# Depthwise convolution as four 32-channel column tiles on a time-shifted copy, in an eight-core decoder layer

### Which function is being tuned?

```python
u = ga.astype(f32) * jax.nn.sigmoid(gb.astype(f32))              # GLU, (B,T,1024)
ucat = jnp.concatenate([conv_buf.astype(f32), u], axis=1)        # 30 earlier rows ahead
c = lax.conv_general_dilated(ucat, conv_w..., feature_group_count=B_WIDTH) + conv_b
new_buf = ucat[:, -(CONV_W - 1):]
cg = c.reshape(B, T, B_GROUPS, B_WIDTH // B_GROUPS)              # 8 groups of 128 channels
mu = jnp.mean(cg, axis=-1, keepdims=True)
var = jnp.mean(jnp.square(cg - mu), axis=-1, keepdims=True)
cn = ((cg - mu) * lax.rsqrt(var + EPS)).reshape(B, T, B_WIDTH) * gn_g + gn_b
o_b = jax.nn.silu(cn)
h = h + jnp.concatenate([o_a, o_b], axis=-1).astype(h.dtype) @ w_out
```

### What does the change do?

u is copied by 16 DMAs for each group into a buffer of four blocks, one for each 32 channels of the group: partition 32r + c of block q holds channel 32q + c, shifted by r time steps. One matmul with a 128x32 matrix then sums four taps of 32 channels, and eight of them, at steps of four time columns, all 31 taps (the 32nd is zero). The four blocks write to partitions 32q to 32q + 31 of the same PSUM bank, in turn, so that a half group has 32 matmuls of 512 columns. The weights no longer hold the mean: the convolution is rounded to bf16 with its bias, a matmul with -1/128 gives minus the mean, VectorE adds it to an fp32 copy, and the square, variance, Ln, Exp, multiply and Silu follow, each on one half. u has two buffers instead of three, and the projections inside the loop use two PSUM banks instead of three. Besides, at the start of the kernel the token tiles have five buffers for the first nine loads instead of three, with other gates on them; the copy of the samples' old convolution rows (1.9 MB, DRAM to DRAM) moves from the loop's first pass into the FFN; some small buffers and banks move.

```diff
-V_LB0, V_LB1, V_HG, V_CB, V_GNG, V_GNB, V_GMIX, V_GFFN, V_GFIN, V_CW = 0, 8, 16, 24, 32, 40, 48, 64, 80, 96
-C_ID, C_MASK, C_RM, C_IND, C_IDC = 0, 128, 256, 768, 832
+V_LB0, V_LB1, V_HG, V_CB, V_GNG, V_GNB, V_GMIX, V_GFFN, V_GFIN, V_WT, V_W30 = 0, 8, 16, 24, 32, 40, 48, 64, 80, 96, 352
+C_ID, C_MASK, C_RM, C_IND, C_IDC, C_M32 = 0, 128, 256, 768, 832, 960
...
         def prep(i, row, n, dst3, dreg, t0, on_act, extra=None, after=()):
-            x = xin[i % 3]
+            x = xinp[i % 5] if i < 9 else xin[i % 3]
+            kx = "xin%d" % (i % 5) if i < 9 else "xim%d" % (i % 3)
             xb = xnb[i % 2]
             ne = n
-            dma("sp", x.f[0:n, :], xall[row:row + n, :], wr=[x.r], key="xin%d" % (i % 3), nb=n * 8192,
...
-        gate = [None, 0, 0, 1, 1, 2, 2, 2, 2]
+        gate = [None, None, None, None, 0, 0, 1, 1, 1]
...
-        ub_ = [T(50024 + i * 535, 535) for i in range(3)]
-        tb_ = [T(51629 + i * 360, 360) for i in range(3)]
-        u46 = T(52709, 368)
-        Dg_ = [T(33640, 1984), T(35624, 1984)]
-        rS = T(37608, 128)
-        csq = T(22808, 512)
-        cr = T(23320, 1024)
-        tail = T(24344, 512)
+        US_ = [T(33640, 2104), T(50024, 2104)]
+        ub_ = [T(35744, 535), T(36279, 535)]
+        Wc_ = [T(36814, 512)]
+        u46 = T(37326, 368)
+        tb_ = [T(52128, 360), T(52488, 360)]
+        csB = T(52848, 256)
+        cs_ = [csA, csB]
+        cy = T(22808, 1024)
+        cr = T(23832, 1024)
         cS = T(24856, 128)
         cSq = T(24984, 64)
+        rS = T(52128, 128)
+        tail_ = [T(23832, 512), T(35744, 512)]
...
+        def conv_shift(g):
+            u = ub_[g % 2]
+            US = US_[g % 2]
+            US3 = US.b.rearrange("p (s t) -> p s t", t=1052)
+
+            def shifts(e, sem):
+                for r in range(4):
+                    for q in range(4):
+                        e.dma_start(out=US3[32 * r:32 * r + 32, q, :],
+                                    in_=u.b[32 * q:32 * q + 32, r:r + 1052]).then_inc(sem, 16)
+            op("sp", shifts, [u.r], [US.r], cost=3.0, key="us%d" % (g % 2), nb=.6e6, ndma=16)
+
         def build_diag(g):
-            Dg = Dg_[g % 2]
-            for (ja, jb) in ((0, 16), (16, 31)):
-                op("dve", lambda e, ja=ja, jb=jb: e.tensor_tensor(
-                    out=Dg.b.rearrange("p (j c) -> p j c", c=128)[:, ja:jb, :],
-                    in0=idcb.b.unsqueeze(1).to_broadcast([128, jb - ja, 128]),
-                    in1=cwh.f[:, g * 31 + ja:g * 31 + jb].unsqueeze(2).to_broadcast([128, jb - ja, 128]),
-                    op=ALU.mult), [idcb.r, cwh.r], [Dg.s(ja)], cost=2.2)
+            Wc = Wc_[0]
+            op("dve", lambda e: e.tensor_tensor(
+                out=Wc.b.rearrange("p (j c) -> p j c", c=32),
+                in0=mask32.unsqueeze(1).to_broadcast([128, 32, 32]),
+                in1=vcol(V_WT + g * 32, 32).unsqueeze(2).to_broadcast([128, 32, 32]), op=ALU.mult),
+                [cst.r, vec.r], [Wc.r], cost=1.3)
 
         def conv_back(g):
-            u, Dg = ub_[g % 3], Dg_[g % 2]
-            D3 = Dg.b.rearrange("p (j c) -> p j c", c=128)
+            US, Wc = US_[g % 2], Wc_[0]
+            US3 = US.b.rearrange("p (s t) -> p s t", t=1052)
+            W3 = Wc.b.rearrange("p (s d c) -> p s d c", d=8, c=32)
             b0 = CPAIR[g % 2]
             for hf in range(2):
+                cs = cs_[hf]
+                sb = (2, 7)[hf]
+                sl = slice(hf * 512, hf * 512 + 512)
+
                 def cv(e, hf=hf):
                     ins = None
-                    for j in range(31):
-                        ins = e.matmul(ps(b0 + hf), D3[:, j, :], u.b[:, hf * 512 + j:hf * 512 + j + 512],
-                                       start=(j == 0), stop=(j == 30))
+                    for d in range(8):
+                        for q in range(4):
+                            ins = e.matmul(ps(b0 + hf)[32 * q:32 * q + 32, :], W3[:, q, d, :],
+                                           US3[:, q, hf * 512 + 4 * d:hf * 512 + 4 * d + 512], start=(d == 0),
+                                           stop=(d == 7))
                     return ins
-                op("pe", cv, [Dg.r, u.r], px=[b0 + hf], cost=cpe(512, 31))
-                op("act", lambda e, hf=hf: e.activation(
-                    out=csq.b[:, hf * 512:hf * 512 + 512], in_=ps(b0 + hf), func=AF.Square, bias=cbc.f[:, g:g + 1]),
-                    [cbc.r], [csq.s(hf)], px=[b0 + hf], cost=cact(512))
-                op("pe", lambda e, hf=hf: e.matmul(ps(7), onesb.b, csq.b[:, hf * 512:hf * 512 + 512],
-                                                   start=True, stop=True), [csq.s(hf), onesb.r], px=[7], cost=.25)
-                op("act", lambda e, hf=hf: e.activation(out=cr.f[:, hf * 512:hf * 512 + 512], in_=ps(7), func=AF.Ln,
-                                                        bias=EPS), [], [cr.s(hf)], px=[7], cost=cact(512), aset=2)
-            op("act", lambda e: e.activation(out=cr.f, in_=cr.f, func=AF.Exp, scale=-0.5), [cr.r], [cr.r],
-               cost=cact(1024), aset=2)
-            op("dve", lambda e: e.scalar_tensor_tensor(
-                out=cr.f, in0=ps(b0, 2), scalar=cbc.f[:, g:g + 1], in1=cr.f, op0=ALU.add, op1=ALU.mult),
-                [cr.r, cbc.r], [cr.r], px=[b0, b0 + 1], cost=1.2)
-            op("act", lambda e: e.activation(out=mix3[:, 8 + g, 0:1024], in_=cr.f, func=AF.Silu, scale=vcol(V_GNG + g),
-                                             bias=vcol(V_GNB + g)), [cr.r, vec.r], [mixT.s(8 + g)], cost=1.1, aset=1)
+                op("pe", cv, [Wc.r, US.r], px=[b0 + hf], cost=2.4)
+                op("act", lambda e, hf=hf, cs=cs: e.activation(out=cs.b, in_=ps(b0 + hf), func=AF.Identity,
+                                                              bias=vcol(V_CB + g)), [vec.r], [cs.r], px=[b0 + hf],
+                   cost=cact(512))
+                op("dve", lambda e, hf=hf, sl=sl: e.tensor_scalar(out=cy.f[:, sl], in0=ps(b0 + hf), scalar1=vcol(V_CB + g),
+                                                                 scalar2=None, op0=ALU.add), [vec.r], [cy.s(hf)],
+                   px=[b0 + hf], cost=.7)
+                op("pe", lambda e, cs=cs, sb=sb: e.matmul(ps(sb), onesn.b, cs.b, start=True, stop=True), [cs.r, onesn.r],
+                   px=[sb], cost=.25)
+                op("dve", lambda e, sl=sl, sb=sb: e.tensor_tensor(out=cy.f[:, sl], in0=ps(sb), in1=cy.f[:, sl], op=ALU.add),
+                   [cy.s(hf)], [cy.s(hf)], px=[sb], cost=.7)
+                op("act", lambda e, cs=cs, sl=sl: e.activation(out=cs.b, in_=cy.f[:, sl], func=AF.Square),
+                   [cy.s(hf)], [cs.r], cost=cact(512))
+                op("pe", lambda e, cs=cs, sb=sb: e.matmul(ps(sb), onesb.b, cs.b, start=True, stop=True), [cs.r, onesb.r],
+                   px=[sb], cost=.25)
+                op("act", lambda e, sl=sl, sb=sb: e.activation(out=cr.f[:, sl], in_=ps(sb), func=AF.Ln, bias=EPS), [],
+                   [cr.s(hf)], px=[sb], cost=cact(512), aset=2)
+                op("act", lambda e, sl=sl: e.activation(out=cr.f[:, sl], in_=cr.f[:, sl], func=AF.Exp, scale=-0.5),
+                   [cr.s(hf)], [cr.s(hf)], cost=cact(512), aset=2)
+                op("dve", lambda e, sl=sl: e.tensor_tensor(out=cy.f[:, sl], in0=cy.f[:, sl], in1=cr.f[:, sl],
+                                                           op=ALU.mult), [cy.s(hf), cr.s(hf)], [cy.s(hf)], cost=.6)
+                op("act", lambda e, sl=sl: e.activation(out=mix3[:, 8 + g, sl], in_=cy.f[:, sl], func=AF.Silu,
+                                                        scale=vcol(V_GNG + g), bias=vcol(V_GNB + g)),
+                   [cy.s(hf), vec.r], [mixT.s(8 + g)], cost=cact(512), aset=1)
 
...
+                if g < 2:
+                    conv_shift(g)
...
         for g in range(8):
             if True:
                 conv_back(g)
+                if g + 1 < 8:
+                    build_diag(g + 1)
                 if g + 2 < 8:
-                    build_diag(g + 2)
+                    conv_shift(g + 2)
                 if g + 3 < 8:
-                    for _ in fronts([g + 3], HB):
+                    for _ in fronts([g + 3], [0, 1]):
                         pass
-                if g == 0:
-                    scn_op = P.ops[-1]
-                    dma("sp", scn_d[:, 0:29, :], sc[:, 1:30, :], key="scn_copy", nb=1.9e6, wr=[P.named("scn")],
-                        after=[scn_op])
...
+            if fp == 8:
+                dma("sp", scn_d[:, 0:29, :], sc[:, 1:30, :], key="scn_copy", nb=1.9e6, wr=[P.named("scn")],
+                    after=[P.ops[-1]])
...
+    cst[:, C_M32:C_M32 + 32] = 0.5 * np.tile(eye[0:32, 0:32], (4, 1))
...
-    vecT[:, V_CW:V_CW + 248] = cw.reshape(31, 8, 128).transpose(2, 1, 0).reshape(128, 248)
+    cwp = np.concatenate([cw, np.zeros((1, 1024), f32)], axis=0)
+    vecT[:, V_WT:V_WT + 256] = cwp.reshape(8, 4, 8, 4, 32).transpose(1, 4, 2, 3, 0).reshape(128, 256)
```

(69 more changed lines are left out.)

### What does the profiler show before the change?

One profiled execution on the slowest core, in us unless ns is written; L12 is line 12 of the kernel. 1 busy time (PEld: TensorE's weight loads), 2 busy tenths in 40 slices (PEclk: granted clock), 3 DMA queues, 4 the chain that ended last, 5 costly groups with the idle time before them and its releaser, 6 DMA issues.

```text
span 1859.2 us, 32740 instructions; the slowest of 8 cores (1829.9 to 1859.2 us)
## 1 busy us (share of the span) xinstructions
PE 1772.8 (95%) x13806; PEld 1230.4 (66%) x13806; DVE 516.3 (28%) x910; ACT 507.9 (27%) x947; POOL 152.5 (8%) x112
## 2 busy tenths in 40 slices
PE   2799999999998998899999999999999999999998
PEld 1687766766654553345566666666666679999997
DVE  2408726557733321332211111111111110000015
ACT  2628537677533424211100000000000000010012
POOL 1000201112220000000100000000000000000000
PEclk8899999999999999887899999999999999999999
DMA  9766656777699604342986686776777828776674
GB/s 194 222 81 130 95 69 110 122 117 150 123 141 162 106 1 50 103 124 69 125 97 61 76 81 66 81 75 74 80 70 77 82 45 104 101 115 88 86 109 185
DMA packets 261902, 188.06 MB, mean 101 GB/s; under 512 B 3163, under 2 KB 254555, under 8 KB 257423
## 3 DMA queue, kind: packets, MB, share of 16 engines
q0 software_dynamic: 210304, 111.15, 53.4%
q1 hardware_dynamic: 51165, 73.76, 13.7%
q10 hardware_dynamic: 288, 1.05, 0.1%
HBM read 271.09 MB, written 27.91 MB: 161 GB/s over the span
## 4 chain that ended last, share of the span: by engine, by line
PE 89%; DVE 4%; DMA 3%; ACT 2%; issue 2%; POOL 0%; DVEq 0%; ACTq 0%; SPq 0%; POOLq 0%
PE PS L634 46%; PE PS L1291 17%; PE PS L1154 7%; PE PS L984 6%; PE PS L522 3%; PE PS L554 3%; DMA arena<-w_in 3%; PE PS L717 2%; PE PS L1313 1%; PE PS L461 1%; DVE arena L970 1%; DVE arena L887 0%; DVE arena L465 0%; PE PS L1179 0%; PE PS L878 0%
## 5 line engine op out<-in xcount | busy, mean ns | idle before, releaser
L634 PE MATMUL PS<-arena 128*128 128x344 bf16 (+4 forms) x6144 | 926.3, 312 | 3.6 <-DVE arena L958 2.5
L634 PEld LDWEIGHTS PS<-arena 128*128 128x128 bf16 x6144 | 598.3, 98 | 311.0 <-issue 4.3
L1291 PE MATMUL PS<-arena 128*128 128x256 bf16 x2816 | 310.7, 273 | 0.0
L1291 PEld LDWEIGHTS PS<-arena 128*128 128x128 bf16 x2816 | 275.8, 98 | 32.6
L1250 DVE TENSOR_TENSOR arena<-PS,arena 128x352 bf16<-128x352 f32 (+1 forms) x132 | 68.5, 519 | 548.3 <-PE PS L634 542.6
L1248 ACT ACTIVATE arena<-PS 128x352 f32<-128x352 f32 (+1 forms) x132 | 60.7, 460 | 559.3 <-PE PS L634 559.3
L1154 PE MATMUL PS<-arena 128*128 128x512 bf16 x512 | 137.7, 438 | 7.1 <-ACT arena L1000 5.1
L984 PE MATMUL PS<-arena 128*128 128x512 bf16 x496 | 109.1, 378 | 3.7 <-DVE arena L997 2.0
L1154 PEld LDWEIGHTS PS<-arena 128*128 128x128 bf16 x512 | 55.7, 110 | 84.3 <-issue 74.8
L1300 ACT ACTIVATE arena<-arena 128x256 bf16<-128x256 f32 x64 | 26.7, 417 | 289.0 <-DVE arena L1298 289.0
L1298 DVE TENSOR_TENSOR arena<-PS,arena 128x256 f32<-128x256 f32 x64 | 27.2, 425 | 258.3 <-PE PS L1291 253.4
(11 more groups left out here) (155 smaller groups left out, 1150.0 us busy)
## 6 DMA issues: line engine op xcount, KB each, us to landing
arena<-w_in POOLq DMA_DIRECT2D x32, 1024.0 KB, 12.5
arena<-xall SPq DMA_DIRECT2D x24, 1024.0 KB, 8.9
arena<-w_up POOLq DMA_DIRECT2D x22, 1024.0 KB, 20.4
arena<-w_gate POOLq DMA_DIRECT2D x22, 1024.0 KB, 17.0
arena<-w_down POOLq DMA_DIRECT2D x8, 2816.0 KB, 31.3
arena<-sh SPq DMA_DIRECT2D x16, 512.0 KB, 5.4
shn<-arena SPq DMA_DIRECT2D x16, 512.0 KB, 5.2
arena<-w_out POOLq DMA_DIRECT2D x4, 2048.0 KB, 35.6
```

Source lines behind the costliest of these rows:

```text
L634: ins = e.matmul(ps(b)[:, 0:n], wv[:, k, m * 128:(m + 1) * 128], src3[:, k, c0:c0 + n], start=(k == 0), stop=(k == 15))
L1291: ins = e.matmul(ps(b)[:, 0:256], hm3[:, k, ti * 128:ti * 128 + 128], wv[:, k, :], start=(k == 0), stop=(k == NFF - 1))
```

### How fast was the old version?

| what | value |
|---|---|
| time, median of 2 | 1866.74 us (1866.03 to 1867.45) |
| profiled execution | 1860.79 us, span 1859.2 us |
| spans of the cores | 1829.9 to 1859.2 us |
| mean granted clock of the cores | 0.967 to 0.985 |
| busy: PE, DVE, ACT, POOL | 95%, 28%, 27%, 8% |
| convolution matmuls (L984) | x496, first at 532.0 us, last at 726.9 us |

### What was expected?

TensorE was taken to bound the kernel at 580 to 620 us, the convolution being on the path; terms of -73 + 4 + 15 + 5 + 3 - 2 = -48 us gave 1818 us, range 1790 to 1855.

### Faster or slower?

The edit saved 4.8% of the run time.

The changed kernel takes 1767.55 us (median of its executions) against 1863.07 us before, 95 us less; the ratio is 0.9524, 95% interval 0.9471 to 0.9578. Ratios in this document leave out executions in which the cores of a whole die ran longer at a lower clock (in one, at 2065.77 us, all four cores of a die had a mean clock of 0.81), or that took over 1.5% longer than the fastest of their kernel.

The account below looks back on a forecast made before the run.

Parts of the forecast that it names:

- the low clock: Low granted clock, 0.79 at 740 to 780 us: more gaps may stretch it, adding 3 us.
- the waits for ScalarE: Convolution groups 5 to 7, where projections no longer hide ScalarE's 9 to 11 us a group: about 15 us of new waiting.
- The tile matmuls: Convolution: 512 column-tile matmuls for 496 full ones, 2.2 us a half group, 36 us in all, taking away 73 us.
- The 16 matmuls for the mean: Norm after the convolution: the means add 16 matmuls on TensorE, 4 us.
- The copies and late weights: Convolution stage, DMA engines saturated from 580 to 620 us: shifted copies and output weights may come late, 5 us.
- The new first loads: Start of the kernel: the new order of the first loads changes the time by -2 us.
- The form that would have made the kernel slower: Convolution: column tiles don't overlap, 512 x 219 ns is 112 us, no gain; the kernel takes about 1885 us.

### Why was the prediction wrong?

The main cause of the outcome is the one that was predicted: the convolution's TensorE time. Its matmuls take 30.6 us instead of 109.1 us at full clock (32 column-tile matmuls in 1.91 us where 62 full ones took 13.57 us), and the changed kernel with full matmuls put back took 1829.3 us against 1766.3 us, so that the tile form with its copies and buffers is 63 us of the 95. Everything else in the change is about 9 us, and the other 23 us are a stretch of low clock that most executions of the kernel before had and the changed kernel seldom had. The size was wrong: -48 us were forecast and -95 us measured. The two terms that failed most are the low clock, forecast at +3 us and measured at about -23 us, and the waits for ScalarE, forecast at +15 us and measured at about -9 us. Term by term:

- The tile matmuls were put at 2.2 us a half group and 36 us in all, on the ground that each brings a weight load; that would take away 73 us. They took 1.91 us and 30.6 us: 78.5 us taken away, 5.5 us better. The weight loads did not show: four tiles pass in the 216 ns from one full matmul to the next, so a half group took a 3.6th of its time before, the tail of the last matmul included. The Trainium skill, page "TensorE: Matmul & The Clock Gate", section "Part 3: Packing small matmuls — row/col tiling", has a measured speed-up of 2.38 for three column tiles of 512 columns; no kernel here had three, and for four the trace's 3.6 decides.
- The 16 matmuls for the mean were put at 4 us. At the 219 ns of a full 512-column matmul they are 3.5 us; this held.
- The waits for ScalarE in the last three groups were put at 15 us of new waiting. All waits of TensorE for ScalarE from 515 to 900 us in the profiled execution together were about 4.5 us (1.9 + 1.7 + 0.6 + 0.3). In the kernel before, the waits for the norm's last steps at the door of the output projection alone were 7.1 us (2.0 + 5.1), because Exp, the multiply and Silu ran on whole groups of 1024 columns. The changed kernel runs them by halves, and its tail got shorter though the chain on ScalarE got longer: the term had the wrong sign. Against all the waits for the norm and the history before, 13.4 us, it is -8.9 us. With full matmuls in the changed kernel, thus the new norm alone, the wait at that door was 1.8 us, which fits the halves as the reason; with more tile matmuls it was 4.0 us, so the order of the work counts too. The prediction counted ScalarE's busy time and did not look at where the old chain held TensorE.
- The copies and late weights were put at 5 us by the share of the DMA engines. The wait was real and larger, and had another cause: issuing 16 small DMAs takes SyncE 11 us and their landing up to 9.6 us more, and with two buffers of u and two of its shifted copy later work waits for that. It cost 10.0 and 12.7 us on the slowest core, 20 us more than such waits cost before, and 10.0 to 11.3 and 2.4 to 12.7 us over the eight. Late output weights did not show among the waits.
- The low clock was forecast to grow by 3 us, and it shrank. The prediction read 0.79 at 740 to 780 us and did not ask what it was. It was two things. One is a dip behind TensorE's pause: filling that pause with useless matmuls made the kernel before about 6 us faster, 4.2 us of it by the clock of the matmuls behind it. The other is the long stretch at 0.81, about 170 us in the output projection and behind it, on six of the eight cores: it makes such a core 23 to 27 us slower (1859.2 against 1832.5 us in one execution; about 1862 against 1839 us for the kernel). By their times 7 of 9 executions of the kernel before had it; of the changed one 1 of 10 did (1801.6 us). Between the medians that is about 23 us of the 95, and this, with the sign of the ScalarE term, put the time below the range. How often the kernel before has it differs between timings (4 of 7 executions on one chip, 3 of 14 on another), and so does this part of the gain.
- The new first loads were put at -2 us; alone, with the moved copy of the old convolution rows, they gave about 3 us.

The sum with the measured terms, for cores at full clock: -78.5 + 3.5 (means) + 4.5 - 13.4 (waits on ScalarE's and VectorE's part of the norm and the history, after and before; the latter are 5.1 + 2.0 + 2.0 + 1.8 + 0.9 + 0.8 + 0.8) + 22.7 - 2.5 (waits that the copies and u's buffers bring, on the slowest core, after and before) - 3 (loads) = -66.7 us, beside the -66.4 us measured between a core at full clock and the slowest core of the changed kernel. It is no closed account, and that it comes so close is partly luck: the dips of the clock behind the pauses of both kernels, TensorE's idle time in the samples' output projection (4.3 us before, 1.2 us after) and the smaller instructions are left out, and the first convolution matmul came 7.4 us earlier where the sum has 3 us.

The form that would have made the kernel slower, tiles that do not overlap, is ruled out: the four tiles start 3 to 5 ns apart.

What stays open is why the stretch at 0.81 comes. The length of the convolution stage does not bring it: with nine taps of 31 in the kernel before the stage was shorter and a pair was low in 3 of 3 executions. The form of the matmuls and a long dense stage do not bring it in most executions either (full matmuls in the changed kernel: 1 of 4; tile matmuls for as long: 0 of 4), and with the moved loads alone it was still there (1 of 3). The kernel before idles 7.1 us as it goes into the output projection, the changed one 2.0 us, and the one with the added tile matmuls 4.0 us. Putting a pause of 7.5 us into the changed kernel gave 2 of 5 executions (1 of 10 without), and filling it in the kernel before left 0 of 12 where the kernel as it was had 3 of 14. Both go the same way, with numbers too small to call the pause shown as a cause. The Trainium skill, page "TensorE: Matmul & The Clock Gate", section "Seeing it yourself", names a peak-current limiter that takes a whole die to 13/16 of the clock, 0.812, and holds it while the load lasts. The value agrees with the 0.81 of the trace. The rest agrees only in part: as a stretch of this kernel it took pairs of cores, not whole dies, and it ended at about 925 us with TensorE busy without a break.

### What carries over to other kernels?

A depthwise convolution on TensorE leaves most of a 128x128 array to zeros; packing four taps of 32 channels on the partitions and four column tiles beside each other cut its time here from 109.1 to 30.6 us, at the price of copies that cost 10.0 and 12.7 us of waits. Their issue takes 11 us for 16 small DMAs; starting it earlier, with more buffers, should help, but no run here tried it. When work is taken out of a stage, look next at who else feeds it: here copies with two buffers gave some 20 us back, and with the old order of loads and a convolution of nine taps a slab of weights came 20.1 us late. Before a low granted clock is carried on into a forecast, compare all cores and several executions: it can be there in most executions of one kernel, on some cores only, and be rare in the next.

### What did the runs show of the hardware?

Column-tile matmuls of 512 columns in four tiles start 3 to 5 ns apart, and the next four 216 ns later at full clock, as one full matmul does after another; each is still 379 ns long, and their 128x32 weight loads (97 ns each) hide beside them. Behind a wait of 12.75 us, at a granted clock of 0.50, 32 of them took 3.61 us instead of 1.91 us. Issuing 16 copies of 66 KB from SyncE took 11 us. A stretch of about 170 us at a granted clock of 0.81 came to pairs of cores (0 and 1, 2 and 3, 4 and 5) at the same time and left the others at 1.00 but for dips behind pauses. And 33 matmuls that compute nothing, put where TensorE stood idle for 7.1 us, made the kernel 6 us faster; the clock over those 40 us was 1.00 instead of 0.87.
